# Encoder block on eight cores: weights laid out by partitions, and the last weight units rounded later

### What is the reference?

```python
h = concat([meta, x])                         # 16 meta tokens + 4096 tokens, width 1024
z = rms_norm(h, norm_mix)
qa, ka, va, qb, kb, vb, ga, gb = split(z @ w_in)          # 1024 x 4352
y_a = differential_attention(qa, ka, va, ...)             # 4 heads, all keys, ALiBi
y_b = windowed_gqa(qb, kb, vb, sink)                      # 8 heads, 2 kv heads, window 128
h = h + (sigmoid(ga) * (y_a @ w_branch_a) + sigmoid(gb) * (y_b @ w_branch_b)) @ w_out
z = rms_norm(h, norm_ffn)
h = h + (silu(z @ w_ff_gate) * (z @ w_ff_up)) @ w_ff_down  # hidden width 2816
out = rms_norm(h, norm_final)[16:]
```

### What was edited?

The host hands every weight over already laid out by partitions, so that one transfer reads and writes one long row per partition: the first-stage weights as [128, 4096] (`w_kvb` as [128, 2048]), the gate weights as [4, 128, 4096], the 42 units as [42, 128, 2048]. The two norm vectors come as [128, 8]. `Wqb` is one transfer in place of eight. The units' semaphores go by groups of 6 in place of 8, 10, 12 and 12. Units 30 to 41 are no longer rounded at `Y` and `W` of tile 0 but at its first twelve `gu` steps, each behind a wait for TensorE's job.

```diff
+    w_k, w_v, w_q, w_qb = [din(n, [128, 4096]) for n in ("w_k", "w_v", "w_q", "w_qb")]
+    w_kvb = din("w_kvb", [128, 2048])
+    w_units = din("w_units", [UNITS, 128, 2048])
+    w_gates = din("w_gates", [4, 128, 4096])
+    n_mix = din("norm_mix", [128, 8])
+    n_ffn = din("norm_ffn", [128, 8])
...
     def scr_group(u):
-        return 0 if u < 8 else 1 if u < 18 else 2 if u < 30 else 3
-    SCR_ALL = (8, 10, 12, 12)
+        return u // 6
...
-        po.dma_start(out=Wk[:], in_=w_in[:, 512:1024].rearrange("(c p) n -> p c n", p=128)).then_inc(d_wk, 16)
+        po.dma_start(out=Wk[:].rearrange("p c n -> p (c n)"), in_=w_k).then_inc(d_wk, 16)
...
-                for g in range(2):
-                    for r in range(4):
-                        po.dma_start(out=Wqb[:, :, r * 128 + g * 64:r * 128 + (g + 1) * 64],
-                                     in_=w_in[:, 1536 + (g * 4 + r) * 64:1536 + (g * 4 + r + 1) * 64].rearrange("(c p) d -> p c d", p=128)
-                                     ).then_inc(d_wqb, 16)
+                po.dma_start(out=Wqb[:].rearrange("p c n -> p (c n)"), in_=w_qb).then_inc(d_wqb, 16)
...
-            elif u < 30:
-                pair, sel = (u - 8) // 2, u % 2
-                wsrc = (w_g, w_u)[sel]
-                po.dma_start(out=w_scr[u].rearrange("p (c n) -> p c n", n=256),
-                             in_=wsrc[:, pair * 256:(pair + 1) * 256].rearrange("(c p) n -> p c n", p=128)
-                             ).then_inc(d_scr[scr_group(u)], 16)
...
+            n = 1024 if u in (35, 41) else 2048
+            po.dma_start(out=w_scr[u][:, 0:n], in_=w_units[u][:, 0:n]).then_inc(d_scr[u // 6], 16)
...
-            elif k == "W" and st[1] == 0 and st[3:] == (1, 1):
-                cast_unit(38 + st[2])
+            elif k == "gu" and st[1] == 0 and st[3:] == (0, 1) and st[2] < 12:
+                po.wait_ge(t_job, ring[st[:4]]["j"] + 1)
+                cast_unit(30 + st[2])
             elif k == "Y" and st[3] == 1:
                 T, f = st[1:3]
-                if T == 0:
-                    cast_unit(30 + f)
...
-        sp.dma_start(out=gmix[:], in_=n_mix.rearrange("(c p) -> p c", p=128), allow_slow_non_contiguous=True).then_inc(d_id, 16)
+        sp.dma_start(out=gmix[:], in_=n_mix).then_inc(d_id, 16)
```

More of the change, by code:

```diff
@@ L672, in build_nc @@
     t_first, a_first, v_first = sem("t_first"), sem("a_first"), sem("v_first")
-    d_kst, d_vst, d_qst, d_scr = sem("d_kst"), sem("d_vst"), [sem("d_qst0"), sem("d_qst1")], [sem(f"d_scr{i}") for i in range(4)]
+    d_kst, d_vst, d_qst, d_scr = sem("d_kst"), sem("d_vst"), [sem("d_qst0"), sem("d_qst1")], [sem(f"d_scr{i}") for i in range(7)]
     d_tab, d_q, d_kv = sem("d_tab"), [sem("d_q0"), sem("d_q1")], [sem("d_kv0"), sem("d_kv1")]
@@ L779, in program_tensor @@
                 elif kind == "QB":
-                    pe.wait_ge(d_wqb, 128)
+                    pe.wait_ge(d_wqb, 16)
             if jb["j"] >= 6:
@@ L1296, in program_gpsimd @@
         po.memset(Vb[:, :, :, 64:65], 1.0).then_inc(p_ones, 1)
-        po.dma_start(out=Wk[:], in_=w_in[:, 512:1024].rearrange("(c p) n -> p c n", p=128)).then_inc(d_wk, 16)
+        po.dma_start(out=Wk[:].rearrange("p c n -> p (c n)"), in_=w_k).then_inc(d_wk, 16)
         def load_weights(k):
             if k == 0:
-                po.dma_start(out=Wkvb[:], in_=w_in[:, 2048:2304].rearrange("(c p) n -> p c n", p=128)).then_inc(d_wkvb, 16)
+                po.dma_start(out=Wkvb[:].rearrange("p c n -> p (c n)"), in_=w_kvb).then_inc(d_wkvb, 16)
@@ L1302, in load_weights @@
             elif k == 1:
-                po.dma_start(out=Wv[:], in_=w_in[:, 1024:1536].rearrange("(c p) n -> p c n", p=128)).then_inc(d_wv, 16)
+                po.dma_start(out=Wv[:].rearrange("p c n -> p (c n)"), in_=w_v).then_inc(d_wv, 16)
             elif k == 2:
-                po.dma_start(out=Wq[:], in_=w_in[:, 0:512].rearrange("(c p) n -> p c n", p=128)).then_inc(d_wq, 16)
+                po.dma_start(out=Wq[:].rearrange("p c n -> p (c n)"), in_=w_q).then_inc(d_wq, 16)
             else:
-                for g in range(2):
-                    for r in range(4):
-                        po.dma_start(out=Wqb[:, :, r * 128 + g * 64:r * 128 + (g + 1) * 64],
-                                     in_=w_in[:, 1536 + (g * 4 + r) * 64:1536 + (g * 4 + r + 1) * 64].rearrange("(c p) d -> p c d", p=128)
-                                     ).then_inc(d_wqb, 16)
+                po.dma_start(out=Wqb[:].rearrange("p c n -> p (c n)"), in_=w_qb).then_inc(d_wqb, 16)
@@ L1313, in load_wg @@
         def load_wg(j):
-            po.dma_start(out=Wg[:, :, j * 512:(j + 1) * 512],
-                         in_=w_in[:, 2304 + j * 512:2304 + (j + 1) * 512].rearrange("(c p) n -> p c n", p=128)).then_inc(d_wg, 16)
+            po.dma_start(out=Wg[:, :, j * 512:(j + 1) * 512], in_=w_gates[j].rearrange("p (c n) -> p c n", n=512)).then_inc(d_wg, 16)
         def cast_unit(u):
[L1319 to L1322, removed]
-                             ).then_inc(d_scr[scr_group(u)], 16)
[L1324 to L1328, removed]
-            elif u < 30:
-                pair, sel = (u - 8) // 2, u % 2
-                wsrc = (w_g, w_u)[sel]
-                po.dma_start(out=w_scr[u].rearrange("p (c n) -> p c n", n=256),
-                             in_=wsrc[:, pair * 256:(pair + 1) * 256].rearrange("(c p) n -> p c n", p=128)
[L1334 to L1340, removed]
@@ L1446, in load_consts @@
             sp.dma_start(out=cst[:], in_=cst_d).then_inc(d_const, 16)
-            sp.dma_start(out=gffn[:], in_=n_ffn.rearrange("(c p) -> p c", p=128), allow_slow_non_contiguous=True).then_inc(d_const, 16)
+            sp.dma_start(out=gffn[:], in_=n_ffn).then_inc(d_const, 16)
             sp.dma_start(out=gfin[:], in_=n_fin.partition_broadcast(128)).then_inc(d_const, 16)
@@ L1489, in load_unit @@
             if u < UNITS:
-                sp.wait_ge(d_scr[scr_group(u)], 16 * SCR_ALL[scr_group(u)])
+                sp.wait_ge(d_scr[scr_group(u)], 16 * 6)
             sp.dma_start(out=Wr[u % NW][:, 0:n], in_=w_scr[w][:, 0:n]).then_inc(d_w[u % NW], 16)
@@ L1568, in build_nc, with by_rows, unit_layout @@
     return nc
+def by_rows(w):
+    return w.reshape(w.shape[0] // 128, 128, w.shape[1]).transpose(1, 0, 2).reshape(128, -1)
+def unit_layout(w_in, w_ba, w_bb, w_out, w_g, w_u, w_d):
+    units = [None] * UNITS
+    for q in range(2):
+        for br in range(2):
+            units[2 * q + br] = by_rows((w_ba, w_bb)[br][:, q * 512:(q + 1) * 512])
+    at = 4
+    for half in range(2):
+        for part in range(2):
+            units[at] = by_rows(w_out[part * 512:(part + 1) * 512, half * 512:(half + 1) * 512])
+            at += 1
+    for pair in range(11):
+        for w in (w_g, w_u):
+            units[at] = by_rows(w[:, pair * 256:(pair + 1) * 256])
+            at += 1
+    for half in range(2):
+        for k in range(6):
+            u = by_rows(w_d[k * 512:min((k + 1) * 512, DFF), half * 512:(half + 1) * 512])
+            units[at] = np.concatenate([u, np.zeros((128, 2048 - u.shape[1]), np.float32)], axis=1)
+            at += 1
+    return np.stack(units)
 def kernel(x, meta_tokens, norm_mix, w_in, lambda_q1, lambda_k1, lambda_q2, lambda_k2, subln_gain, sink_logits,
@@ L1574 @@
     cst, wt, bw, ident = make_consts()
+    by_partition = lambda a: np.ascontiguousarray(f32(a)[0].reshape(8, 128).T)
+    w = f32(w_in)[0]
     nc = build_nc()
     shared = {
-        "meta_tokens": f32(meta_tokens), "w_in": f32(w_in)[0], "w_branch_a": f32(w_branch_a)[0],
-        "w_branch_b": f32(w_branch_b)[0], "w_out": f32(w_out)[0], "w_ff_gate": f32(w_ff_gate)[0],
-        "w_ff_up": f32(w_ff_up)[0], "w_ff_down": f32(w_ff_down)[0], "norm_mix": f32(norm_mix)[0],
-        "norm_ffn": f32(norm_ffn)[0], "norm_final": f32(norm_final), "lambda_q1": f32(lambda_q1)[0],
+        "meta_tokens": f32(meta_tokens), "w_k": by_rows(w[:, 512:1024]), "w_v": by_rows(w[:, 1024:1536]), "w_q": by_rows(w[:, 0:512]),
+        "w_qb": by_rows(w[:, 1536:2048].reshape(D, 2, 4, 64).transpose(0, 2, 1, 3).reshape(D, 512)),
+        "w_kvb": by_rows(w[:, 2048:2304]),
+        "w_gates": np.stack([by_rows(w[:, 2304 + j * 512:2304 + (j + 1) * 512]) for j in range(4)]),
+        "w_units": unit_layout(w, f32(w_branch_a)[0], f32(w_branch_b)[0], f32(w_out)[0], f32(w_ff_gate)[0],
+                               f32(w_ff_up)[0], f32(w_ff_down)[0]),
+        "norm_mix": by_partition(norm_mix),
+        "norm_ffn": by_partition(norm_ffn), "norm_final": f32(norm_final), "lambda_q1": f32(lambda_q1)[0],
         "lambda_k1": f32(lambda_k1)[0], "lambda_q2": f32(lambda_q2)[0], "lambda_k2": f32(lambda_k2)[0],
```

### What does the profiler show before the change?

The page is one execution under the profiler, slowest core; times in us unless marked ns, Lnnn a source line. Parts: engine busy times, 40 slices in busy tenths (PEclk is TensorE's granted clock), DMA queues, the critical chain, the costliest instruction groups (busy, mean ns, idle before and its releaser), DMA issues.

```text
span 2690.7 us, 50653 instructions; the slowest of 8 cores (2654.5 to 2690.7 us)
## 1 busy us (share of the span) xinstructions
PE 2521.5 (94%) x17296; PEld 1220.5 (45%) x17296; DVE 1049.5 (39%) x1899; ACT 1365.9 (51%) x2334; POOL 440.7 (16%) x596
## 2 busy tenths in 40 slices
PE   5999989899799999999999999999999999999898
PEld 2444434344344444444444444444444444444333
DVE  3333201012343454345444543453444354435532
ACT  2222246465366556656565666556655655655211
POOL 3011012012210221122112211221131122102200
PEclk9889989999899999999999999999999999999999
DMA  9966387955883363346234532543264336322542
GB/s 187 188 133 142 85 215 165 184 144 195 191 162 99 142 212 116 97 146 228 99 99 160 198 115 83 198 173 108 82 221 147 110 101 244 123 93 79 212 131 96
DMA packets 164290, 397.10 MB, mean 148 GB/s; under 512 B 23936, under 2 KB 72832, under 8 KB 159952
## 3 DMA queue, kind: packets, MB, share of 16 engines
q1 hardware_dynamic: 104304, 308.48, 35.3%
q0 software_dynamic: 59744, 85.39, 16.5%
HBM read 357.09 MB, written 88.64 MB: 166 GB/s over the span
## 4 chain that ended last, share of the span: by engine, by line
PE 82%; DMA 8%; DVE 3%; issue 2%; ACT 2%; POOL 1%; SPq 1%; DVEq 0%; ACTq 0%; POOLq 0%
PE psf L958 23%; PE psf L973 12%; PE psf L881 12%; PE psf L855 8%; PE psf L913 5%; DMA g_scr<-gst 5%; PE psf L937 4%; PE psf L925 4%; PE psf L816 2%; PE psf L789 2%; PE psf L801 2%; PE psf L813 2%; PE psf L862 2%; PE psf L865 1%; PE psf L887 1%
## 5 line engine op out<-in xcount | busy, mean ns | idle before, releaser
L1038 ACT ACTIVATE Pt<-psf,cst 128x512 bf16<-128x512 f32 x1160 | 733.8, 684 | 354.8 <-PE psf L855 351.8
L958 PE MATMUL psf<-mT,Wr 128*128 128x512 bf16 x2816 | 702.3, 381 | 8.2 <-DVE tg L1267 3.9
L1041 ACT ACTIVATE Pt<-psf 128x512 bf16<-128x512 f32 (+1 forms) x572 | 322.4, 591 | 362.3 <-DVE psf L1155 218.8
L881 PE MATMUL psf<-kvv,Pt 128*128 128x129 bf16 x5664 | 442.1, 222 | 22.8 <-DVE ybb L1198 7.3
L881 PEld LDWEIGHTS psf<-kvv,Pt 128*128 128x128 bf16 x5664 | 368.1, 98 | 187.7 <-issue 68.2
L958 PEld LDWEIGHTS psf<-mT,Wr 128*128 128x128 bf16 x2816 | 239.3, 98 | 300.0 <-issue 96.5
L973 PE MATMUL psf<-Wr,hidT 128*128 128x512 bf16 x1408 | 352.9, 380 | 0.5 <-issue 0.2
L855 PE MATMUL psf<-qt,kvk 64*128 64x512 bf16 x1416 | 277.1, 387 | 26.1 <-ACT Pt L1041 13.3
L913 PE MATMUL psf<-Zt,Wg 128*128 128x512 bf16 x1024 | 257.9, 388 | 21.6 <-ACT gst L1050 21.6
L1267 DVE SCALAR_TENSOR_TENSOR tg<-tg,psf 128x512 f32<-128x512 f32 x176 | 120.7, 686 | 308.0 <-ACT tg L1068 308.0
L1155 DVE SCALAR_TENSOR_TENSOR psf<-wtab,psf 128x512 f32<-128x512 f32 x256 | 165.0, 690 | 114.1 <-PE psf L855 113.7
(11 more groups left out here) (116 smaller groups left out, 2119.1 us busy)
## 6 DMA issues: line engine op xcount, KB each, us to landing
Wr<-w_scr SPq DMA_DIRECT2D x320, 512.0 KB, 4.2
g_scr<-gst SPq DMA_DIRECT2D x128, 256.0 KB, 5.0
sgG<-g_scr SPq DMA_DIRECT2D x64, 512.0 KB, 12.3
kvv<-v_scr POOLq DMA_DIRECT2D x16, 1032.0 KB, 8.3
xt<-x SPq DMA_DIRECT2D x32, 512.0 KB, 7.2
kvk<-k_scr POOLq DMA_DIRECT2D x16, 1024.0 KB, 5.3
h<-x SPq DMA_DIRECT2D x32, 512.0 KB, 5.6
out<-h SPq DMA_DIRECT2D x32, 512.0 KB, 3.2
```

The source lines that it names most:

```text
L881: ins = pe.matmul(PS3[:, ob, oo:oo + 129], lhsT=Pt[n % 2][:rows, s, qb * 128:(qb + 1) * 128], rhs=va, start=(it["first"] and ri % 3 == 0), ...
L958: ins = pe.matmul(bank(rbank(name)), lhsT=w[:, c * 256 + f % 2 * 128:c * 256 + (f % 2 + 1) * 128], rhs=mT[:, c, :], start=(c == 0), stop=( ...
L1038: act.activation(out=Pt[n % 2][:, half, :], in_=PS3[:, sbank(n, half), :], func=AF.Exp, scale=0.125, bias=cst[:, col:col + 1]).then_inc(a_ ...
L1041: act.activation(out=Pt[n % 2][:rows, half, :], in_=PS3[:rows, sbank(n, half), :], func=AF.Exp, scale=0.125).then_inc(a_p, 1)
```

### What were the times without the change?

| what | value |
|---|---|
| time, median of 3 runs (lowest, highest) | 2681.95 us (2678.82, 2736.79) |
| profiled execution: time; span of its slowest core | 2692.48 us; 2690.7 us |
| spans of the 8 cores | 2654.5 to 2690.7 us |
| granted TensorE clock, mean, of the 8 cores | 0.975 to 0.988 (slowest core 0.976) |
| busy: TensorE, ScalarE, VectorE, GpSimd | 94%, 51%, 39%, 16% |
| DMA packets: all; under 512 B; under 2 KB | 164290; 23936; 72832 |
| PE busy in 0 to 20, 20 to 40, 60 to 80 us | 1.60, 10.97, 15.44 us |
| PE busy in 320 to 400, 480 to 560, 640 to 720, 720 to 800 us | 69.31, 71.53, 71.56, 66.03 us |
| mean busy share of the DMA engines, 480 to 560 us; 1400 to 2000 us | 1.01; 0.42 |
| median landing of `sgG<-g_scr` (64 issues); of `g_scr<-gst` (128) | 12.3 us; 5.0 us |
| median landing of `w_scr<-w_ff_gate` (512 KB); of `w_scr<-w_ff_down` (512 KB) | 29.1 us; 33.8 us |

### Did it help?

Change in run time: +0.95%.

The changed kernel takes 2703.96 us (median of 5 executions) against 2681.95 us, a ratio of 1.0095 with a 95% interval from 1.0075 to 1.0115: about 1% slower. Executions in which the cores of a die ran longer and at a lower clock than the rest are left out of every ratio here.

The account below looks back on a forecast made before the run. TensorE, busy 94% of the span, was taken as the bound, with only its idle time before 800 us winnable: 12 + 15 + 12 = 39 us, so 2682 - 39 = 2643 us, between 2616 and 2668.

Parts of the forecast that it names:

- The gates: Gates stage: ScalarE waits for its stores, TensorE waits 21.6 us for ScalarE; 15 us to be won.
- with an eighth of the packets: Gates: rounding beside ScalarE's stores was to go in an eighth of the packets, for 15 us won.
- The start: Kernel start: TensorE loses 24.9 us to scaled blocks and 4.6 us to Wqb; 12 of these 29.5 us won.
- The norm vector read in rows: Start: the 4 KB norm vector's transfer of 14.11 us was to land in about 4.4 to 5 us.
- Wqb's transfer was to halve: Start: Wqb's transfer of 28.75 us was to halve; TensorE loses 4.6 us to it.
- The first branch products: First branch products: stored gates take 31.99 us beside rounding, TensorE waits 13.9 us; rounding later was to win 12 us.
- The feared way to slower: Denser work holds the granted clock at 0.81 for 400 us more, costing 76 us, about 2719 us; slower by over 2%: 0.04.

### Why was the prediction wrong?

It forecast 2643 us (2616 to 2668); measured were 2703.96 us, a ratio of 1.0095 to before (interval 1.0075 to 1.0115).

The main cause of the loss is the size of the packets in which the weight units are rounded. Laid out by partitions, a unit of [128, 2048] is one contiguous run on both sides, and its transfer goes as 16 packets of 32 KB of about 4.5 us each, one per DMA engine, in place of rows of 512 B or 1 KB. The engines serve GpSimd's and SyncE's queues in turns, so a gate store's rows of 2 KB wait behind these packets: the longest landing of a store rose from 17.8 to 47.5 us, and the gates' stage (from the last store of the first stage to the last store of a gate) from 351.8 to 391.5 us (medians over the cores). The number that shows it: with the host rows broken so that the same units go in packets of 1 KB, and all else as changed, the gates took 350.8 us and the longest landing was 18.7 us; with the new unit layout alone put into the kernel before, the gates took 387.1 us and the kernel 1.0210 times the time of before (interval 1.0074 to 1.0346). The 39.7 us lost in the gates outweigh the 15.2 us won right behind them.

Point by point:

- **The gates, forecast 15 us won; measured 39.7 us lost.** This is the step that failed: "with an eighth of the packets" the rounding was to disturb the stores less, and ScalarE, which waits for the stores, was to hold TensorE up less. It took the number of packets for the disturbance. The typical store did land sooner (median 5.0 us before, 2.7 us after, on the slowest cores), but in a burst of ten units one packet held an engine for 4.5 us or more, and TensorE's wait for ScalarE's gate instructions grew from 21.6 to 49.7 us. The layout also gave a different packet than the change's name says, 32 KB and not 4 KB; both sides of the transfer in the diff are contiguous, so this could have been asked of the diff. With true rows of 4 KB the gates still took 366.7 us, so that would have been no gain either. Why packets of 4 KB still cost 15 us, and packets of 1 KB nothing, is left open: no run shows how many packets of either size one turn holds.
- **The start, forecast 12 us won; measured 3 us at best.** The norm vector read in rows was to land in 4.4 to 5 us, and landed in 13.26 us (before 14.11). It is issued behind two blocks of x of 512 KB on the same queue, and Wk is loaded beside it; its shape was hardly the cost. That it waits for these bytes is argued from the order of issues, no run moved it. Wqb's transfer was to halve and took 27.6 us (before 28.75); but it is one issue in place of eight, at 25.0 us, so it landed at 52.6 us in place of 64.9, and TensorE's wait of 4.6 us for it is gone. The first tile did go faster: the first store of the windowed queries was issued at 63.7 us for 73.9 us on core 6. But with only the first-stage weights, the gate weights and the norm vectors laid out by partitions, the end of the first stage moved from 307.1 to 304.0 us, because a load of x then took 25.74 us and TensorE stood for it. That load was issued at 107.2 us; the constants and two stores (landings of 13 to 26 us) stood on its queue, and units were rounded beside it, while the last gate weights landed at 107.5 us. Which of these slowed it is not shown. The lead was given back to the next transfer. In the changed kernel nothing was left (307.8 us).
- **The first branch products, forecast 12 us won; measured 15.2 us.** The mechanism was right, and only the size a little small: without rounding beside it the load of the stored gates fell from 31.99 to 16.75 us on the chain, and the rest of tile 0 from 251.2 to 236.0 us. It stays at 235.6 and 236.3 us with packets of 4 KB and 1 KB, and with only the first stage changed it is 250.9 us, so it belongs to the later rounding (or to the units' groups of 6, which no run separates from it); with 32 KB packets at the old place it is 271.0 us. What the rounding costs at its new place, tile 0's feed-forward, is already inside the 236.0 us; behind the first output store nothing changed (1749.7 us before, 1750.6 us after).
- **The feared way to slower, a lower granted clock over hundreds of us, did not come.** The means by core are 0.978 to 0.982 after, 0.975 to 0.988 before. The clock fell inside a new hole, from 1.00 at 465 to 470 us to 0.50 at 485 to 490 us, after TensorE had stopped.

With packets of 1 KB the stages add up to 2639.7 us for 2659.8 us before, 20 us less in the profiled execution; the timed ratio, 0.9964, has an interval of 0.9902 to 1.0026 that still holds 1.

### What carries over to other kernels?

A bulk transfer that nobody waits for should go in small packets when a transfer that somebody does wait for runs beside it: here 42.5 us in place of 28.6 us per unit cost no stage anything, and in the bursts stores landed in a median of 12.7 us in place of 46.1 us. Before a transfer's rows are made "long", look whether both sides become one contiguous run, and read the real packet size from MB and packets of the queue; padding one side by some elements breaks the run. Moving bulk traffic away from a stage that waits for a load went with 15 us won whatever the packets were, and a head start is worth only what the next shared limit leaves of it: here at best 3 us.

### What did the runs show of the hardware that was not expected?

- Two queues on the same engines did not share by bytes. In the bursts, SyncE's queue moved 24, 62 and 102 GB/s beside rounding packets of 32, 4 and 1 KB (1.20 MB in 50 us, 2.46 MB in 40 us, 4.18 MB in 41 us), and the same two unit loads of 512 KB landed in 48.2, 25.9 and 14.4 us.
- Large packets were no faster as such: at 32 KB the engines were full (share 1.02) while 114 GB/s were moved, and a MB of rounding took 148, 143 and 140 us of engine time in packets of 32, 4 and 1 KB.
- Large packets were not interrupted: for 3 us and more at a time no packet of SyncE's queue started, and all its 118 data packets of those 23 us (467 to 490 us) start in the four moments at which the engines changed from one 32 KB packet to the next.
- Handing a vector of 4 KB over in rows, so that it is 128 runs instead of single elements, changed its landing by less than 1 us (14.11 to 13.26 us) where it stood behind 1 MB of other loads.
